# The convolution's last tap on ACT, DVE's taps in turn over two tiles, in an eight-core trunk kernel

## What was changed

The tap of the row itself (tap 3) with the bias becomes an Identity activation with a per-channel scale and bias on ACT, called in the step before the one in which DVE adds the other taps. DVE's multiply-by-tap-0-and-add-bias is gone; taps 0, 1 and 2 are multiply-adds, tap by tap over the half's two channel tiles. The waits that guard `uc[h]` move to ACT with the first writer.

```diff
+        def act_tap(c, h):
+            if c >= 0:
+                A.wait_ge(g_ucb.h, g_ucb.at((c - 1, h)))
+                A.wait_ge(v_in.h, v_in.at(("ix", c - 1, h)))
+            A.wait_ge(a_out.h, a_out.at(("U", c, 3)))
+            for k2 in range(2):
+                ct = 2 * h + k2
+                out, rows_of = conv_rows(c, h, k2)
+                ins = A.activation(out=out, in_=rows_of[3], func=AF.Identity, bias=cvec[:, ct, 4:5], scale=cvec[:, ct, 3:4])
+            ins.then_inc(a_tap.h, a_tap.up((c, h)))
+
         def dve_conv(c, h):
-            if c >= 0:
-                V.wait_ge(g_ucb.h, g_ucb.at((c - 1, h)))
-                V.wait_ge(v_in.h, v_in.at(("ix", c - 1, h)))
-            V.wait_ge(a_out.h, a_out.at(("U", c, 3)))
+            V.wait_ge(a_tap.h, a_tap.at((c, h)))
...
-                V.tensor_scalar(out=out, in0=src[0], scalar1=cvec[:, ct, 0:1], scalar2=cvec[:, ct, 4:5],
-                                op0=ALU.mult, op1=ALU.add).then_inc(v_conv.h, v_conv.up((c, h, k2, 0)))
-                for j in range(1, 4):
-                    V.wait_ge(v_conv.h, v_conv.at((c, h, k2, j - 1)))
-                    V.scalar_tensor_tensor(out=out, in0=src[j], scalar=cvec[:, ct, j:j + 1], in1=out,
+            for j in range(3):
+                for k2 in range(2):
+                    out, rows_of = conv_rows(c, h, k2)
+                    if j:
+                        V.wait_ge(v_conv.h, v_conv.at((c, h, k2, j - 1)))
+                    V.scalar_tensor_tensor(out=out, in0=rows_of[j], scalar=cvec[:, 2 * h + k2, j:j + 1], in1=out,
                                            op0=ALU.mult, op1=ALU.add).then_inc(v_conv.h, v_conv.up((c, h, k2, j)))
...
                 on(s + 1, act_keys, 2)
+                on(s + 1, act_tap, 0)
                 on(s, act_decays, 0)
                 on(s + 1, act_own_rows)
                 on(s, act_decays, 1)
                 on(s + 1, act_query_gate)
+                on(s + 1, act_tap, 1)
```

More of the change, by code:

```diff
@@ L266, in program @@
         v_conv = signal("v_conv")
+        a_tap = signal("a_tap")
         g_ucb = signal("g_ucb")
@@ L436, in act_u @@
             if c >= 2:
-                A.wait_ge(v_conv.h, v_conv.at((c - 2, 1, 1, 3)))
+                A.wait_ge(v_conv.h, v_conv.at((c - 2, 1, 1, 2)))
                 A.wait_ge(g_tail.h, g_tail.at(c - 2))
@@ L525, in pool_tail @@
                 if c >= 1:
-                    G.wait_ge(v_conv.h, v_conv.at((c - 1, 1, 1, 3)))
+                    G.wait_ge(v_conv.h, v_conv.at((c - 1, 1, 1, 2)))
                 G.tensor_copy(out=ub[(c + 1) % 2][:, :, 0:3], in_=ub[c % 2][:, :, 512:515]).then_inc(g_tail.h, g_tail.up(c))
@@ L539, in pool_gelu_argument, with conv_rows @@
             G.tensor_tensor(out=y[:], in0=y[:], in1=x[:], op=ALU.mult).then_inc(g_gel.h, g_gel.up(("arg", c)))
+        def conv_rows(c, h, k2):
+            ct = 2 * h + k2
+            if c == SMP:
+                return uc[h][:, k2, 0:128].rearrange("p (s t) -> p s t", s=2), [ubs[:, ct, :, j:j + 64] for j in range(4)]
+            return uc[h][:, k2, :], [ub[c % 2][:, ct, j:j + 512] for j in range(4)]
+        def act_tap(c, h):
[4 more added lines that the diff above has]
+            for k2 in range(2):
+                ct = 2 * h + k2
+                out, rows_of = conv_rows(c, h, k2)
+                ins = A.activation(out=out, in_=rows_of[3], func=AF.Identity, bias=cvec[:, ct, 4:5], scale=cvec[:, ct, 3:4])
+            ins.then_inc(a_tap.h, a_tap.up((c, h)))
         def dve_conv(c, h):
-            if c >= 0:
-                V.wait_ge(g_ucb.h, g_ucb.at((c - 1, h)))
-                V.wait_ge(v_in.h, v_in.at(("ix", c - 1, h)))
-            V.wait_ge(a_out.h, a_out.at(("U", c, 3)))
+            V.wait_ge(a_tap.h, a_tap.at((c, h)))
             if c == 0:
@@ L567, in pool_cast @@
             n = rows(c)
-            G.wait_ge(v_conv.h, v_conv.at((c, h, 1, 3)))
+            G.wait_ge(v_conv.h, v_conv.at((c, h, 1, 2)))
             if c >= 0:
```

## The program it belongs to

```python
def causal_conv(x, past, w, bias):
    xp = jnp.concatenate([past, x], axis=1)
    t = x.shape[1]
    y = bias + xp[:, 0:t] * w[0]
    for j in range(1, CONV_WIDTH):          # CONV_WIDTH = 4
        y = y + xp[:, j:j + t] * w[j]
    return y, xp[:, -(CONV_WIDTH - 1):]
...
uc, conv_new = causal_conv(u, conv_past, w_conv, b_conv)
hseq, h_last = rg_lru(uc, h_past, w_r, b_r, w_i, b_i, lam)
# rg_lru: r, i = sigmoid(block matmuls of uc); a = exp(log_a(r));
#         h = scan of a, sqrt(1 - a^2) * i * uc
```

## The kernel as it stood

| | |
|---|---|
| time, median of 3 | 2603.14 us |
| the profiled execution's own time | 2603.51 us |
| its span on the slowest core | 2602.2 us |
| busy over the span: PE, DVE, ACT, POOL | 77%, 72%, 67%, 14% |
| convolution's multiply-adds (L563), 192 of them | 176.3 us, 918 ns each |
| 283.2 to 319.0 us: PE, DVE, ACT busy | 30.48, 33.89, 29.09 us |
| 319.0 to 355.0 us: PE, DVE, ACT busy | 32.42, 34.09, 28.43 us |

### Its profile

How to read it: one execution, slowest core, us unless ns; L and a number is a source line. 1 busy time by engine, 2 the same in 40 slices (tenths; PEclk the granted TensorE clock), 3 DMA queues, 4 the chain that set the end, 5 groups by cost and what they waited for, 6 DMA issues and landing times.

```text
span 2602.2 us, 41339 instructions; the slowest of 8 cores (2588.5 to 2602.2 us)
## 1 busy us (share of the span) xinstructions
PE 2010.2 (77%) x11298; PEld 836.2 (32%) x11298; DVE 1871.9 (72%) x2809; ACT 1754.6 (67%) x2445; POOL 364.5 (14%) x398
## 2 busy tenths in 40 slices
PE   1899888988374777766766776667998599999993
PEld 1444444444121222211221221213444244444441
DVE  1499999998686899999999999995445603434355
ACT  1587888887696999999999999995224441111132
POOL 4122222222101000000000000000110033333321
PEclk8899999999587999999999999999999899999996
DMA  8343334432119111111111111102833423322226
GB/s 164 108 122 104 97 108 119 122 90 54 37 50 186 46 41 42 41 41 38 41 41 37 42 41 37 42 21 43 100 30 116 162 38 43 50 38 33 33 74 185
DMA packets 133758, 185.97 MB, mean 71 GB/s; under 512 B 56608, under 2 KB 91424, under 8 KB 131488
## 3 DMA queue, kind: packets, MB, share of 16 engines
q1 hardware_dynamic: 85936, 148.46, 19.6%
q0 software_dynamic: 47600, 34.87, 10.3%
HBM read 169.91 MB, written 48.26 MB: 84 GB/s over the span
## 4 chain that ended last, share of the span: by engine, by line
PE 36%; ACT 21%; issue 17%; DVE 16%; DMA 6%; SPq 2%; POOL 1%; ACTq 1%; DVEq 1%; POOLq 0%
ACT sb_ee L985 10%; PE big L1364 9%; PE big L1377 8%; DVE sb_uc L563 5%; PE big L1215 5%; ACT sb_lb L993 4%; PE big L920 4%; DMA y_own<-sb_xty 3%; ACT sb_ab L1001 3%; DVE sb_rr L657 2%; DMA sb_W<-w_in 2%; PE po L975 2%; PE big L936 1%; PE big L355 1%; PE pe L355 1%
## 5 line engine op out<-in xcount | busy, mean ns | idle before, releaser
L985 ACT ACTIVATE sb_ee<-big 128x1024 bf16<-128x1024 f32 (+3 forms) x650 | 616.2, 1111 | 36.8 <-PE big L925 36.5
L1042 DVE TENSOR_TENSOR sb_ww<-sb_ee,sb_ab 128x2048 bf16<-128x2048 bf16 (+3 forms) x325 | 346.6, 1067 | 77.1 <-ACT sb_ab L1001 73.0
L993 ACT ACTIVATE sb_lb<-sb_pp 128x1024 bf16<-128x1024 bf16 (+3 forms) x325 | 371.6, 1143 | 8.7 <-DVE sb_pp L1033 8.1
L1443 DVE TENSOR_TENSOR sb_facc<-sb_facc,big 128x512 f32<-128x512 f32 x238 | 162.2, 687 | 290.1 <-PE big L1377 290.0
L1001 ACT ACTIVATE sb_ab<-big 128x1024 bf16<-128x1024 f32 (+3 forms) x325 | 359.8, 1107 | 14.8 <-PE big L936 14.8
L920 PE MATMUL big<-sb_QT_all,sb_kv 64*128 64x512 bf16 (+3 forms) x1280 | 239.5, 364 | 154.4 <-ACT sb_ee L985 100.6
L1401 ACT ACTIVATE sb_rl<-big 128x512 f32<-128x512 f32 (+1 forms) x160 | 85.0, 533 | 328.8 <-PE big L1364 319.1
L936 PE MATMUL big<-sb_lb,sb_ntri 128*128 128x512 bf16 (+3 forms) x650 | 178.9, 358 | 105.3 <-ACT sb_lb L993 104.4
L948 PE MATMUL big<-sb_lb,sb_nutri 128*128 128x512 bf16 (+3 forms) x616 | 168.1, 355 | 101.5 <-ACT sb_ab L1001 100.7
L1007 DVE TENSOR_SCALAR sb_ee<-sb_ee 128x2048 bf16<-128x2048 bf16 (+3 forms) x325 | 199.8, 615 | 48.7 <-ACT sb_ee L985 45.6
L920 PEld LDWEIGHTS big<-sb_QT_all,sb_kv 64*128 64x128 bf16 x1280 | 74.0, 94 | 402.7 <-issue 401.7
(11 more groups left out here) (175 smaller groups left out, 3147.3 us busy)
## 6 DMA issues: line engine op xcount, KB each, us to landing
sb_kv<-KV_d SPq DMA_DIRECT2D x160, 256.0 KB, 2.5
sb_xT<-xT SPq DMA_DIRECT2D x16, 2048.0 KB, 12.1
KV_d<-sb_kvc SPq DMA_DIRECT2D x32, 512.0 KB, 4.5
X_d<-sb_x1s SPq DMA_DIRECT2D x17, 512.0 KB, 3.2
sb_xty<-X_d SPq DMA_DIRECT2D x17, 512.0 KB, 4.3
sb_xt<-xown SPq DMA_DIRECT2D x16, 512.0 KB, 5.2
y_own<-sb_xty SPq DMA_DIRECT2D x16, 512.0 KB, 5.1
sb_W<-w_in POOLq DMA_DIRECT2D x40, 128.0 KB, 28.0
```

The source lines that it names most:

```text
L985: A.activation(out=ee[n % 5][:, g, :, lo:512], in_=ZZ[:, g, :, lo:512], func=AF.Exp).then_inc(a_e.h, a_e.up((n, g)))
L993: A.activation(out=lb[n % 2][:, :, lo:512], in_=pp[n % 2][:, :, lo:512], func=AF.Ln, bias=1.0).then_inc(a_l.h, a_l.up(n))
L1042: V.tensor_tensor(out=ww[n % 2][:, :, :, lo:512], in0=ee[n % 5][:, :, :, lo:512], in1=stick, op=ALU.mult).then_inc(v_w.h, v_w.up(n))
```

## Forecast, written ahead of the run

DVE was taken to bound the first stage; four TENSOR_SCALAR worth 2.6 us a chunk, less 0.3 us lost to waits, gave 2.3 us times 16 chunks, 37 us, hence 2566 us, 2550 to 2588 in 8 of 10 cases.

## On the chip

The kernel now needs 1.0% less time.

The kernel after takes 2578.6 us (median of 4 runs, 2577.45 to 2579.07) against 2603.81 us before (now 4 runs, 2601.69 to 2609.07): ratio 0.990, 95% interval 0.9882 to 0.9917. Some executions of any of these kernels run several per cent longer, with the cores of one die at a lower granted clock, and they are left out of every time and ratio in this document. It is faster by 25 us, where 37 us were forecast; 2578.6 us lies inside the forecast's range of 2550 to 2588 us. The profiled execution took 2577.45 us; its slowest core, core 4, spans 2576.1 us, core 3 (which was the slowest before) 2571.6 us.

The account below looks back on a forecast made before the run.

Parts of the forecast that it names:

- DVE sets the pace in the first stage: First stage, some eight chunks: DVE busy 273 of 290 us against ACT's 236, so DVE is the limit.
- the four TENSOR_SCALAR are worth 2.6 us a chunk: DVE's convolution: taking four off saves 0.66 us each, start to start of the dependent multiply-add, all on the path.
- taken in turn over the two channel tiles they hardly gain, as three of one chain already take 2.46 us: DVE's remaining multiply-adds: alternating them between the two tiles was claimed to gain hardly anything.
- ACT's waits take 0.3 us a chunk of the gain: First stage: 0.3 us a chunk lost to tight ACT slack before the decays and ACT's waits for DVE's value copies.
- ACT's busy time: ACT, first stage: four more 128x512 passes, 2.7 us a chunk, raise it from 29.3 to 32.0 us.
- The slack of 1.27 us: First half's decays ended at 288.14, DVE took them at 289.41; this slack meets 1.34 us of new taps ahead.
- a chunk is 36.0 us: First stage: chunk length before the change, from which about 34 us of DVE and 29.3 us of ACT were taken.
- DVE's own limit of 33.4 us a chunk: First stage after the change: a chunk in which DVE alone counts, set against ACT's 32.0 us; called tight.
- The way to a slower end, the engines waiting for each other in turn: ACT feeding DVE's convolution at both halves: 32.0 + 4.4 (wait) + 1.3 (table load) = 37.7 us a chunk, about 2630 us; slower 0.06.

## Looking back

### Why the prediction was right in direction and too large in size

**What made the kernel faster.** Main cause: DVE was the limit of the first stage, and in the kernel before its chained multiply-adds stood apart. Each of a tile's three multiply-adds waited for the one in front and started 0.85 us after it; taken in turn over two tiles they start 0.66 us apart. With this order alone, and nothing moved to ACT, the kernel took 2576.7 us against 2602.4 us, ratio 0.9882 (0.9841 to 0.9923): as much as the whole change with its 0.990. The tap on ACT is not needed for the gain, though it would have brought most of it by itself: with the old order kept, the ratio was 0.9943 (0.9913 to 0.9973). The two parts don't add, since with the tap on ACT, ACT's cycle is the limit at 34.1 us a chunk in either order.

**Step: DVE sets the pace in the first stage. Right.** Each lightening of DVE alone shortened it: by the order 35.2 to 33.5 us a chunk, and without the four TENSOR_SCALAR as well, in a kernel that leaves out one tap's weight and the bias and gives nothing to ACT, to 31.8 us.

**Step: the four TENSOR_SCALAR are worth 2.6 us a chunk. Nearly right as a mechanism, and lost in the sum.** The 2.6 us are four times 0.66 us, from the start of one to that of the multiply-add that depends on it. With the new order in place two of them take 1.00 us in turn, and taking all four away with nothing given to ACT was worth 1.7 us a chunk, 25.0 us in the stage. ACT's taps took 26.7 us back.

**Step: "taken in turn over the two channel tiles they hardly gain, as three of one chain already take 2.46 us". Wrong; here the sum failed first.** 2.46 us was read as close to the busy time of three. It is 3 x 0.75 = 2.25 us busy and 0.10 us of gap between each two, and independent ones overlap besides: six in turn take 4.05 us, not 4.92. The order was worth 1.7 us a chunk and 26.8 us of the stage by itself.

**Step: ACT's waits take 0.3 us a chunk of the gain. Wrong, 2.3 us.** That is the distance between the 31.8 us of a chunk at which DVE alone could go and the 34.1 us after. ACT's busy time was foreseen well: 32.0 us forecast, 231.20 of 250 us measured, which is 31.5 us of a 34.1 us chunk. What was missing is TensorE's clock.

The taps stand right ahead of ACT's pass of squares, so they delay it; TensorE, which has the sums of these squares next in its order, then stands idle for 3.0 us in a steady chunk, and behind that its granted clock, over the sums, is 0.54 of full speed, so that the eight sums take 3.41 instead of 1.89 us. ACT, which has only its copies of u to do meanwhile, waits 2.0 us for them, where it waited 0.5 us in the steady chunks of the kernel before. In the one chunk behind the start-up in which the sums of the kernel after ran at full clock, the chunk took 32.6 us. So 1.5 of the 2.3 us are the lower clock, and 0.8 us are ACT's cycle at full clock, which is that much longer than DVE's.

Taking the taps away gave a chunk of 31.8 us; halving their width brought back 21.6 of the 26.7 us; moving ACT's copy of the query, 0.58 us, into the wait, with no work removed, brought 13.6 us, and the chunks of that kernel with full clock took 32.2 us, the others 33.1 to 33.6 us. No run kept TensorE busy in that place with the taps as they are. The slack of 1.27 us ahead of the first half's decays, which the prediction weighed against 1.34 us of taps, was used up as it said, and more: DVE now waits 8.9 us there in seven chunks. That wait costs nothing by itself, since ACT never waits for DVE there.

**Step: a chunk is 36.0 us. Wrong by 0.8 us.** It was the width of the windows that had been cut, not a distance between two equal instructions; ACT's squares start 35.2 us apart. DVE's own limit of 33.4 us a chunk, worked out from 36.0 without the order's gain, is 31.8 us.

**The sum.** The prediction had 2.6 us for the TENSOR_SCALAR, nothing for the order and 0.3 us lost, so 2.3 us a chunk. In the same terms the steady chunk gave 1.7 + 1.7 - 2.3 = 1.1 us, which in 16 chunks is 18 us and not 37. The stage gave 25.1 us because its chunks are not all steady: the fourteen from the third pass of squares to the last gained 18.6 us, 1.3 us each, and the steps behind the last squares, in which ACT has no squares to do, 6.5 us more. That the forecast came within 12 us is partly luck, as a gain left out and these ends made up for part of the loss that was too small.

**The way to a slower end, the engines waiting for each other in turn. Half seen.** DVE does wait for ACT, 0.7 us at the second half's taps and 1.3 us at the decays of a chunk. But no extra table load came, and ACT's old wait of 4.4 us for the scan vanished instead of adding, as DVE's scan came sooner. With ACT's taps added and DVE's work as before, the worst case for this rival, the ratio was 1.0023 (0.9975 to 1.0072).

### What to carry to other kernels

Ahead of moving work off a busy engine, look whether its instructions wait for one another: two independent chains taken in turn can give as much as a whole operation fewer, at no cost to any other engine. The limit that follows isn't the next engine's busy time but its cycle, its waits included; ask what the new work stands in front of, and whether someone waits behind it. If that is TensorE, look at its granted clock behind the idle time: here a later pass of squares cost ACT nothing by itself, but 1.5 us a chunk through the slower sums. Measure the period of a loop from one instruction to its next occurrence, and run each half of a two-part change alone, since halves that hit the same next limit don't add.

### What the runs showed of the hardware

- DVE starts an independent multiply-add before the last has ended (0.66 us apart at 0.75 us busy) and a dependent one, behind a semaphore wait, 0.10 us after it (0.85 us apart). The Trainium skill ("VectorE: DVE Perf Modes", The DRAIN you can't avoid) says of eight copies that a semaphore after each costs nothing; no run here shows that case. What costs here is waiting for the instruction directly in front: those taken in turn wait on a semaphore too, for the last but one.
- TensorE's granted clock fell behind an idle time of 2.4 us, and had not behind one of 1.7 us. The length of the idle time alone does not decide: in the kernel with the order alone the sums once ran at full clock behind 2.79 us, in the kernel after behind 2.24 us. The windows of the kernel after around one idle time and the sums behind it, and of the kernel before around the same place:

```profile
290.10:292.50 2.40, 0.02 (x2) 0.03 (x1) 2.40 (x3) 2.40 (x2) 2.31 (x2) 1.00 0.00 0
292.50:295.10 2.60, 2.60 (x9) 1.05 (x10) 2.60 (x4) 1.58 (x4) 0.65 (x1) 0.71 0.00 0
295.10:297.50 2.40, 2.40 (x8) 0.91 (x7) 2.23 (x2) 2.21 (x3) 2.04 (x2) 0.60 0.00 0
```

```profile
298.80:300.50 1.70, 0.04 (x1) 0.00 (x0) 1.52 (x2) 1.70 (x2) 1.55 (x2) 1.00 0.36 138
300.56:302.50 1.94, 1.89 (x8) 0.68 (x8) 1.83 (x3) 1.58 (x4) 1.20 (x2) 1.00 0.01 2
```

  The third number from the end is the granted clock: after an idle stretch of 2.40 us it is 0.71 and 0.60 of full speed, a mixture of the two levels 2.4 and 1.2 GHz, and eight sums take 2.53 us. Before, behind 1.70 us of idle time, it stayed at 1.00 and they took 1.89 us. ACT's wait for them went from 0.46 to 1.10 us, by as much as the sums are longer. In the steady chunks of the kernel after, with 2.99 us of idle time, the sums take 3.41 us and ACT waits 1.98 us.
- An Identity pass of 128x512 with scale and bias per partition took 848 ns in the mean, of 128x256 631 ns: halving the width saves a quarter.
